# Sampled branch at the front: page scores and top-k rounds of the sampled rows ahead of the prompt's

## The chip, the cores and the metric

The kernel runs on one core of a Trainium2 chip. A core has five engines that run side by side and meet at semaphores: TensorE (PE in the profile, with its weight loads as PEld) for matrix products and transposes, VectorE (DVE), ScalarE (ACT), GpSimd (POOL) and SyncE (SP), which issues most of the DMA transfers. SBUF and PSUM are its memories. The metric is device time in microseconds for one execution, the median of the runs.

## The reference

One step of a one-layer decoder. `x_prompt` has 1024 tokens and `x_sample` has 64 (8 sequences of 8 new tokens, each with 4096 earlier keys in pages). Both go through one input projection. Group A is a gated chunk MLP (`ua`, `va`), group B is sparse attention: an indexer scores every key, the 256 best keys of each query are gathered, and softmax attention runs over those.

```python
xn = rmsnorm(x, norm1_g)
ua, va, q, k, v, iq, iw, ik = split(xn @ w_in)
a_out = gelu(ua) * (tril(w_s) @ headnorm(gelu(va)) + b_s)     # inside chunks of 128
scores[t, s] = sum_h iw[t, h] * relu(iq[t, h] . ik[s])        # the indexer
idx = top_k(where(admissible, scores, -1e30), 256)
b_out = softmax(q . k[idx] / 8 + rel_bias[bucket(dist)]) @ v[idx]
h = x + concat(a_out, b_out) @ w_o
y = final_norm(h + (silu(conv3(norm(h) @ w_gate)) * (norm(h) @ w_up)) @ w_down)
```

The keys of the sampled rows are the 4096 of the pages (`cache_idx_k`, `cache_k`, `cache_v` through `page_table`) and the 8 new ones.

## The kernel before

The program is written out by hand, engine by engine: each of the five engines has one block of code whose order is the order of its instructions, and semaphores (`s_...`) tie the blocks together. The tokens are nine tiles `t`: 0 to 7 of the prompt (128 rows each), and tile 8 (`NT`) with the 64 sampled rows. `w_in` is used in seven pieces `CHUNKS` (`small` for `iw` and `ik`, `iq`, `q`, `k`, `v`, `ua`, `va`), and an item (c, t) of `order` is one projection tile: eight matmuls of TensorE (L1472, in float32), then an evacuation by ScalarE, and for the first four pieces a transpose. Pieces of `w_in` go through a ring `wring` of two slots.

Stages in the order of the program:

1. All nine x tiles are loaded, normalised (root on POOL, scale and gain on VectorE at L1121 and L1127) and transposed; then `small` and `iq` are projected.
2. During `iq`, index scores are made: `index_dots(i)` on TensorE (L1507), ReLU on ScalarE (L942), weighted sums on VectorE (`index_scores(i)`, L1159 to L1168), for the prompt's tiles 2 to 7 and then for the sampled rows' own new keys.
3. `prompt_topk`: 32 rounds on VectorE over the six tiles (L1176 MAX8, L1179 MATCH_REPLACE8), each round taking the eight largest. In the same time TensorE scores the pages: 16 units `un` of 16 pages (`load_index_pages` on SP, L548; turns L1532, dots L1549, head sums L1553), with one or two projection tiles of `q`, `k` and `v` between units.
4. The sampled rows' 32 rounds on VectorE over 2112 scores (L1195 to L1201), then the pick: two half lists are merged and page rows computed (L1212 to L1245), turned by TensorE (L1591) and copied out (L1247 to L1249). Meanwhile `ua` and `va` are projected, POOL normalises the gate, and the chunk mix runs.
5. `sampled_bias` (L1256 to L1260), then the attention loop: 64 steps, each one prompt tile of one head (logits, softmax, values) and one sampled row r, whose keys POOL gathers into a ring `kv` of four slots (copy L803, gathers L806), whose products VectorE forms (L1285, L1299), and whose done mark `s_kd` lets POOL reuse the slot:

```python
if not first:
    pool.wait_ge(used, it * 4 + (s - 3))
```

6. Values of the sampled rows, output projection, and the conv FFN.

On VectorE stages 2 to 5 are one program, one behind the other:

```python
for i in range(2, NT + 1):
    index_scores(i)
prompt_topk(range(2, NT))
...
dve.wait_ge(s_cs, 2)
```

`s_cs` is raised when half of the page scores is copied out, so 2 means all.

## Time and profile before

| | us |
|---|---|
| median of 3 runs | 2387.38 |
| lowest, highest | 2385.24, 2394.17 |
| span of the profiled execution | 2395.2 |
| busy TensorE, VectorE, ScalarE, GpSimd | 1908.2, 1290.9, 547.2, 439.1 |

The profile shows one execution. Its span runs from the first to the last instruction; it is the profiled execution's own time as far as the profile has one, and it stands 7.8 us over the median of the runs. An engine's busy time is the sum of its instructions; the chain of waits and the stages in the section of rows tell which of it mattered.

### The profile page before, as it was taken

What the parts mean: (1) busy time and instruction counts of PE and PEld (TensorE: products, weight loads), DVE (VectorE), ACT (ScalarE), POOL (GpSimd) and SP (SyncE); (2) the same over time, 40 slices, a digit from 0 to 9 for tenths busy, and PEclk for the clock granted to TensorE, in tenths of its full rate; (3) what the DMA queues carried; (4) which work ended last, traced back from release to release, by engine and by line L of the source; (5) the groups of instructions that cost most, each with busy time, mean ns of one, the idle gap of its engine ahead of it and who ended that gap; (6) DMA issues with size and microseconds to landing.
All of it is one profiled execution on the core that took longest, in us unless ns stands there. A gap on an engine that the chain in (4) does not pass through costs nothing.

```text
span 2395.2 us, 23831 instructions
## 1 busy us (share of the span) xinstructions
PE 1908.2 (80%) x7856; PEld 1320.9 (55%) x7856; DVE 1290.9 (54%) x1803; ACT 547.2 (23%) x908; POOL 439.1 (18%) x684
## 2 busy tenths in 40 slices
PE   5998999999500057776765888599999999899997
PEld 5544444444200044454443322399999999887875
DVE  2138999999999855555666100423232323234444
ACT  2134222110200002221111010323232323233333
POOL 2000000006500023333334576000000000000000
PEclk6899999999755556677766899799999999999999
DMA  3101122130000054444435876111111111153533
GB/s 119 56 1 53 40 81 65 70 69 0 2 0 0 20 137 121 116 129 121 123 118 165 267 215 193 33 53 37 50 37 51 37 50 37 60 188 126 156 116 110
DMA packets 154702, 205.07 MB, mean 86 GB/s; under 512 B 57331, under 2 KB 105820, under 8 KB 154496
## 3 DMA queue, kind: packets, MB, share of 16 engines
q1 hardware_dynamic: 131376, 131.10, 18.1%
q0 software_dynamic: 22240, 72.12, 10.4%
q10 hardware_dynamic: 1024, 1.05, 0.1%
q8 instruction: 35, 0.57, 0.1%
q14 instruction: 27, 0.22, 0.0%
HBM read 187.26 MB, written 16.80 MB: 85 GB/s over the span
## 4 chain that ended last, share of the span: by engine, by line
PE 57%; issue 22%; POOL 9%; POOLq 5%; DVE 2%; ACT 2%; DMA 1%; SPq 1%; ACTq 0%; DVEq 0%
PE ps L1737 22%; PE ps L1472 15%; PE ps L1768 12%; POOLq L804 5%; POOL arena L826 4%; PE ps L1507 2%; PE ps L1549 1%; PE ps L1553 1%; PE ps L1684 1%; POOL arena L806 1%; POOL arena L772 1%; PE ps L1532 1%; ACT arena L942 1%; POOL arena L777 1%; DVE hT_part L1357 1%
## 5 line engine op out<-in xcount | busy, mean ns | idle before, releaser
L1737 PE MATMUL ps<-hT_part,ffn_weight_parts 128*128 128x364 f32 (+1 forms) x3168 | 529.9, 330 | 4.7 <-DVE ffn_weight_parts L1385 4.7
L1737 PEld LDWEIGHTS ps<-hT_part,ffn_weight_parts 128*128 128x128 f32 x3168 | 529.7, 189 | 4.9 <-issue 4.9
L1472 PE MATMUL ps<-arena 128*128 128x512 f32 (+3 forms) x1008 | 412.2, 571 | 6.8 <-ACT arena L903 3.6
L1472 PEld LDWEIGHTS ps<-arena 128*128 128x128 f32 (+1 forms) x1008 | 189.1, 206 | 219.1 <-issue 218.9
L1768 PE MATMUL ps<-w_down_parts,gated_parts 128*128 128x512 f32 (+1 forms) x1188 | 277.0, 396 | 15.0 <-DVE arena L1438 9.1
L1768 PEld LDWEIGHTS ps<-w_down_parts,gated_parts 128*128 128x128 f32 (+1 forms) x1188 | 220.5, 186 | 71.2 <-issue 16.0
L806 POOL DMA_INDIRECT arena<-in_cache_k,arena x128 | 140.4, 1097 | 273.2 <-issue 273.2
L1424 DVE TENSOR_TENSOR w_down_parts<-arena,w_down_parts 128x1024 fp32r<-128x1024 f32 x66 | 80.9, 1226 | 160.6 <-ACT gated_parts L1091 160.6
L1179 DVE MATCH_REPLACE8 arena<-arena 128x384 f32<-128x384 f32 (+2 forms) x192 | 165.7, 876 | 0.0
L1285 DVE SCALAR_TENSOR_TENSOR arena<-arena 128x1024 f32<-128x1024 f32 x64 | 78.4, 1225 | 161.8 <-DMA arena<-in_cache_k,arena 160.2
L1591 PE MATMUL ps<-arena 64*128 64x64 f32 x4 | 0.7, 325 | 206.4 <-DVE arena L1245 206.4
L1176 DVE MAX8 arena<-arena 128x8 f32<-128x384 f32 (+2 forms) x192 | 155.5, 879 | 9.9 <-issue 9.8
L1651 PE MATMUL ps<-arena 128*128 128x128 f32 x288 | 61.5, 359 | 115.4 <-ACT arena L1000 77.3
L1399 DVE TENSOR_SCALAR arena<-arena 128x1024 f32 (+3 forms) x44 | 22.8, 562 | 233.8 <-ACT arena L1066 233.8
L1000 ACT ACTIVATE arena<-arena 128x128 f32<-128x128 f32 (+3 forms) x64 | 49.6, 775 | 392.3 <-DVE arena L1295 392.3
L1684 PE MATMUL ps<-arena 128*128 128x512 f32 (+1 forms) x288 | 132.0, 613 | 0.0
L826 POOL DMA_INDIRECT arena<-in_cache_v,arena x128 | 123.4, 964 | 39.7 <-issue 35.3
L1651 PEld LDWEIGHTS ps<-arena 128*128 128x128 f32 x288 | 45.1, 184 | 136.2 <-ACT arena L1000 133.6
L1591 PEld LDWEIGHTS ps<-arena 64*128 64x128 f32 x4 | 0.5, 212 | 206.6 <-DVE arena L1245 206.6
L1089 ACT ACTIVATE w_down_parts<-arena 128x1024 fp32r<-128x1024 f32 x66 | 70.0, 1060 | 172.6 <-PE ps L1768 172.6
L1615 PE MATMUL ps<-arena 64*128 64x512 f32 (+2 forms) x192 | 106.5, 675 | 1.4 <-DVE arena L1260 1.4
L1343 DVE TENSOR_TENSOR arena<-ps,arena 128x1024 f32<-128x1024 f32 (+1 forms) x9 | 11.0, 1223 | 178.9 <-PE ps L1684 178.9
(238 smaller groups left out, 2218.9 us busy)
## 6 DMA issues: line engine op xcount, KB each, us to landing
arena<-in_w_down SPq DMA_DIRECT2D x66, 512.0 KB, 3.7
arena<-sampled_queries SPq DMA_DIRECT2D x64, 256.0 KB, 4.1
arena<-in_w_in SPq DMA_DIRECT2D x6, 2048.0 KB, 8.2
arena<-in_w_gate SPq DMA_DIRECT2D x22, 512.0 KB, 3.8
arena<-in_w_up SPq DMA_DIRECT2D x22, 512.0 KB, 3.9
arena<-in_cache_idx_k SPq DMA_DIRECT2D x256, 32.0 KB, 1.8
arena<-in_x_prompt SPq DMA_DIRECT2D x8, 512.0 KB, 4.5
arena<-in_w_o SPq DMA_DIRECT2D x2, 2048.0 KB, 14.0
```

What stands on the lines that cost most here:

```text
L804: nc.gpsimd.drain()
L806: pool.indirect_dma_start(out=kv[:, s, c * W:(c + 1) * W], out_offset=None, in_=cache[0].rearrange("n p h d -> (n p) (h d)"), in_offset=ba ...
L826: pool.indirect_dma_start(out=v_rows[4 * odd + j][:, c * W:(c + 1) * W], out_offset=None, in_=io["cache_v"][0].rearrange("n p h d -> (n p) ...
L1176: nc.vector.max(eight, sc)
L1179: nc.vector.match_replace(sc, eight, sc, TAKEN)
L1424: nc.vector.tensor_tensor(d_parts[:, s, 1, :], d_raw[:, raw_slot, :], d_parts[:, s, 0, :].bitcast(F32), ALU.subtract)
L1472: ins = nc.tensor.matmul(ps[0:r, bank_of(n), 0:width], xT[:, k, t * P:t * P + r], w[:, k, :], start=(k == 0), stop=(k == KD - 1))
L1615: nc.tensor.matmul(o[:, 0:e - a], qT[lo:lo + HD, h // 2, i * P:(i + 1) * P], kT[lo:lo + HD, h // 2, a:e], start=True, stop=True)
L1651: ins = nc.tensor.transpose(ps[:, 4 + g % 2, (k % 4) * P:(k % 4 + 1) * P], rb[:, m % 2, k * P:(k + 1) * P], ident)
L1684: ins = nc.tensor.matmul(ps[0:r, bank + half, :], mixT[:, k, t * P:t * P + r], wo[:, k, half * 512:(half + 1) * 512], start=(k == 0), stop ...
L1737: ins = nc.tensor.matmul(ps[:, 3 * w + g, 0:e - a], w_parts[w][:, i, k * P:(k + 1) * P], hT[j][k][:, a:e], start=(k + n == 0), stop=(k + n ...
L1768: ins = nc.tensor.matmul(ps[0:r, 2 * j + half, :], a_parts[:, s, x, j * P:j * P + r], d_parts[:, s, y, half * 512:(half + 1) * 512], start ...
```

## The change

The sampled rows' part of the indexer moves ahead of the prompt's. `order` begins with the sampled tile's `small` and `iq`; its x tile is loaded first, and pieces 0 and 1 of `w_in` are loaded ahead of the prompt's x tiles. The own-key scores and all 16 page units follow. In the page stage the other eight x tiles are loaded (six by ScalarE's queue), turned one behind each of the units 0 to 7 (`turn_x`), and the prompt's `small` tiles projected behind the units 8 to 15. Then TensorE projects `iq`, `q`, `k`, `v` without a break, while VectorE does the sampled rounds and the pick. TensorE turns the picked rows, then projects `va` (now ahead of `ua`) with the prompt's index dots between its tiles. VectorE scores the prompt, does the prompt's rounds, the bias and the attention loop. The page buffers move to the `kT` region and the pick's outputs to the `lists` region; the weights from `q` on are loaded after the last page.

```diff
 CHUNKS = [("small", 6 * W, H + HD), ("iq", 5 * W, W), ("q", 2 * W, W), ("k", 3 * W, W), ("v", 4 * W, W),
-          ("ua", 0, W), ("va", W, W)]
+          ("va", W, W), ("ua", 0, W)]
...
-        ikc = view("ikc", 2048).rearrange("p (s j e d) -> p s j e d", s=2, e=2, d=HD)
-        ikcT = view("ikc", 2048, 2048).rearrange("p (s n) -> p s n", s=2)
+        ikc = view("kT", 2048).rearrange("p (s j e d) -> p s j e d", s=2, e=2, d=HD)
+        ikcT = view("kT", 2048, 2048).rearrange("p (s n) -> p s n", s=2)
...
+        x_order = [NT] + list(range(NT))
+        x_at = {t: j for j, t in enumerate(x_order)}
+        order = [(0, NT), (1, NT)] + [(c, t) for c in (0, 1) for t in range(NT)]
+        order += [(c, t) for c in range(2, len(CHUNKS)) for t in range(TILES)]
+        item_at = {job: n for n, job in enumerate(order)}
...
+        after_chunk = [1 + max(n for n, (k, _) in enumerate(order) if k == c) for c in range(len(CHUNKS))]
+        tjob = [job for job in order if job[0] < 4]
+        tjob.insert(2, ("dup", NT))
         tjob_at = {job: i for i, job in enumerate(tjob)}
...
-        order = [(c, t) for c in range(len(CHUNKS)) for t in range(TILES)]
-        between = []
-        for un in range(2 * SB):
-            between.append(list(range(2 * TILES + 3 * un // 2, 2 * TILES + 3 * (un + 1) // 2)))
...
+        SMALL = range(2, 2 + NT)
+        score_at = {t: j for j, t in enumerate([NT] + list(range(2, NT)))}
...
-                if index and n >= TILES:
-                    index(n - TILES - 2)
+                if index and 2 <= order[n][1] < NT:
+                    index(order[n][1])
...
             def load_w(c):
                 _, c0, width = CHUNKS[c]
                 if c >= 2:
-                    sp.wait_ge(s_mm, n_of(c - 1, 0))
+                    sp.wait_ge(s_mm, after_chunk[c - 2])
...
+            sp.dma_start(xring[0:SROWS, 0, :], io["x_sample"].rearrange("b t d -> (b t) d")).then_inc(s_x[0], 16)
...
-            load_x(1)
-            load_x(2)
+            load_w(0)
+            load_w(1)
...
-            load_w(0)
-            load_w(1)
-            for t in range(3, TILES):
-                load_x(t)
-            load_w(2)
+            for j in (1, 2):
+                sp.dma_start(xring[:, j, :], io["x_prompt"][0, (j - 1) * P:j * P, :]).then_inc(s_x[j], 16)
             sp.wait_ge(s_pt, 16)
-            sp.wait_ge(s_xTp, TILES)
...
             load_index_pages(0, 0, True)
-            load_w(3)
...
             with sp.Fori(1, 4) as it:
                 load_index_pages(it, 0)
-            with sp.Fori(4, 6) as it:
+            sp.wait_ge(s_scm, 1)
+            sp.dma_start(scd[SROWS:P, HALF:SCORES], scn[0:SROWS, :]).then_inc(s_scn, 16)
+            sp.wait_ge(s_toev, 1)
+            sp.dma_start(toep_dram, toep_row[0:H, :].unsqueeze(1).to_broadcast([H, P, NEAR])).then_inc(s_tod, 16)
+            with sp.Fori(4, 8) as it:
                 load_index_pages(it, 1)
-            load_w(4)
-            with sp.Fori(6, 8) as it:
-                load_index_pages(it, 1)
-            sp.wait_ge(s_scm, NT - 1)
-            sp.dma_start(scd[SROWS:P, HALF:SCORES], scn[0:SROWS, :]).then_inc(s_scn, 16)
-            sp.wait_ge(s_ch, 4 * SB)
...
+            for c in range(2, 6):
+                load_w(c)
+            sp.wait_ge(s_list, 1)
+            sp.dma_start(val_b[0:SROWS, :], val[SROWS:P, :]).then_inc(s_move, 16)
+            sp.dma_start(pos_b[0:SROWS, :], pos[SROWS:P, :]).then_inc(s_move, 16)
+            sp.wait_ge(s_pick, 1)
+            sp.dma_start(dist_dram, turn_f[0:SROWS, :]).then_inc(s_di, 16)
+            load_w(6)
+            sp.wait_ge(s_scm, len(score_at))
             sp.dma_start(ws_in, io["w_s"][0].rearrange("h t s -> t h s")).then_inc(s_ws, 16)
-            for c in range(5, 7):
-                load_w(c)
...
-                if (c, t) == (4, NT - 1):
+            pool.wait_ge(s_scm, len(score_at))
+            for t in range(TILES):
+                r = rows_of(t)
+                if t == 4:
                     pool.wait_ge(s_wse, 1)
                     link(nc.gpsimd.affine_select(out=wsT, in_=wsT, compare_op=ALU.is_ge, fill=0.0, base=0,
                                                  pattern=[[0, H], [1, P]], channel_multiplier=-1))
                     nc.gpsimd.memset(wsd, 0.0).then_inc(s_wsc, 1)
-            for t in range(TILES):
-                r = rows_of(t)
-                pool.wait_ge(s_z, n_of(6, t) + 1)
+                pool.wait_ge(s_z, n_of(5, t) + 1)
...
-            run_items(range(2 * TILES), evacuate, evacuate_t, index_relus)
-            turn_last(2 * TILES - 1, evacuate_t)
-            index_relus(NT - 1)
+            run_items(range(2), evacuate, evacuate_t)
+            turn_last(1, evacuate_t)
             index_relus(NT)
-            m = (NT - 1) * H
-            act.wait_ge(s_sc, m)
+            act.wait_ge(s_sc, H)
...
-                run_items(between[un], evacuate, evacuate_t)
+                if un < 8:
+                    if un + 3 < TILES:
+                        act.wait_ge(s_xTp, un + 1)
+                        act.dma_start(xring[:, un % 3, :], io["x_prompt"][0, (un + 2) * P:(un + 3) * P, :]).then_inc(s_x[un % 3], 16)
+                    if 2 < un + 2 < TILES:
+                        square(un + 2)
+                else:
+                    run_items(range(un - 6, un - 5), evacuate, evacuate_t)
+            run_items(range(SMALL[-1] + 1, after_chunk[4]), evacuate, evacuate_t)
+            run_items(range(after_chunk[4], after_chunk[5]), evacuate, evacuate_t, index_relus)
+            run_items(range(after_chunk[5], after_chunk[5] + 3), evacuate, evacuate_t)
...
-            def scale(t):
+            def scale(j):
+                t = x_order[j]
                 r = rows_of(t)
-                dve.wait_ge(s_root, t + 1)
-                nc.vector.tensor_scalar(xring[0:r, t % 3, :], xring[0:r, t % 3, :], rstd[0:r, t:t + 1], None, ALU.mult).then_inc(s_xn, 1)
-            def gain(t):
+                dve.wait_ge(s_root, j + 1)
+                nc.vector.tensor_scalar(xring[0:r, j % 3, :], xring[0:r, j % 3, :], rstd[0:r, t:t + 1], None, ALU.mult).then_inc(s_xn, 1)
...
-            gain(TILES - 1)
+            scale(0)
+            scale(1)
+            gain(0)
...
-            for i in range(2, NT + 1):
-                index_scores(i)
-            prompt_topk(range(2, NT))
+            index_scores(NT)
+            for j in range(1, TILES):
+                if j + 1 < TILES:
+                    scale(j + 1)
+                gain(j)
...
-            own_hits = prod[rows, 0:ST * P].rearrange("p (t n) -> p t n", t=ST)
-            dve.wait_ge(s_mm, 7 * TILES)
+            own_hits = scd[rows, 0:ST * P].rearrange("p (t n) -> p t n", t=ST)
...
             nc.vector.drain().then_inc(s_nmT, 1)
+            for i in range(2, NT):
+                index_scores(i)
+            prompt_topk(range(2, NT))
...
+            def turn_x(j):
+                r = rows_of(x_order[j])
+                pe.wait_ge(s_xn, j + 1)
+                if j:
+                    pe.wait_ge(s_tev, tjob_at[("dup", NT)] + 1)
+                    pe.wait_ge(s_xT, j)
                 for c in range(KD):
...
+            turn_x(0)
 
             def project_tile(c, t):
...
-                pe.wait_ge(s_xT, t + 1)
-                if n >= 2:
-                    pe.wait_ge(s_z, n if FIRST_BETWEEN < n < AFTER else n - 1)
+                if n == SMALL[0]:
+                    pe.wait_ge(s_xT, TILES)
+                elif n in SMALL:
+                    pe.wait_ge(s_z, n)
+                elif n <= SMALL[-1] + 2:
+                    pe.wait_ge(s_xT, 1)
+                else:
+                    pe.wait_ge(s_z, n - 1)
                 if n == 0:
                     pe.wait_ge(s_col, 1)
+                if n == SMALL[-1] + 1:
+                    pe.wait_ge(s_cs, 2)
...
-            run_items(range(TILES + 1), project_tile, transpose_z)
+            run_items(range(2), project_tile, transpose_z)
+            turn_last(1, transpose_z)
...
-            run_items(range(TILES + 1, 2 * TILES), project_tile, transpose_z, index_dots)
-            turn_last(2 * TILES - 1, transpose_z)
-            index_dots(NT - 1)
             index_dots(NT)
-            m = (NT - 1) * H
-            pe.wait_ge(s_tev, 2 * TILES + 1)
+            pe.wait_ge(s_tev, tjob_at[("dup", NT)] + 1)
...
-                run_items(between[un], project_tile, transpose_z)
-            pe.wait_ge(s_cs, 2)
+                if un < 8:
+                    turn_x(un + 1)
+                else:
+                    run_items(range(un - 6, un - 5), project_tile, transpose_z)
+            run_items(range(SMALL[-1] + 1, after_chunk[4]), project_tile, transpose_z)
+            pe.wait_ge(s_pick, 2)
+            for k, src in enumerate((rows_f, turn_f)):
...
+            nc.tensor.transpose(ps[0:SROWS, 0, 2 * P:2 * P + SROWS], new_mask[0:SROWS, :], ident[0:SROWS, 0:SROWS]).then_inc(s_pickT, 1)
+            pe.wait_ge(s_nmT, 1)
+            run_items(range(after_chunk[4], after_chunk[5]), project_tile, transpose_z, index_dots)
+            run_items(range(after_chunk[5], after_chunk[5] + 3), project_tile, transpose_z)
...
-            pe.wait_ge(s_pick, 2)
             pe.wait_ge(s_am, TILES)
```

The new order on three engines, at the places that decide what is done when.

VectorE where the rounds change over. Before, behind the last tiles of the prompt's rounds (L1183) the sampled rounds begin:

```order
L1183 TENSOR_SCALAR arena<-arena 128x896
L1183 TENSOR_SCALAR arena<-arena 128x1024
L1194 UNCONDITIONAL_BRANCH [waits page_scores_evacuated,own_scores_moved,bias_by_distance_stored]
L1195 MAX arena<-arena 128x8
L1197 MAX_INDEX arena<-arena 128x8
L1198 ISA
L1198 COPY arena<-arena 128x8
L1200 MATCH_REPLACE arena<-arena 128x2112
L1201 ISA
L1201 COPY arena<-arena 128x8
L1194 REGISTER_ALU
L1194 COMPARE_AND_BRANCH
```

After the change the same loop begins behind the gains of the x tiles (L1129):

```order
L1129 TENSOR_TENSOR arena<-ps,arena 128x8x128 [waits xT_in_psum] x2
L1195 UNCONDITIONAL_BRANCH [waits page_scores_evacuated,own_scores_moved,bias_by_distance_stored]
L1196 MAX arena<-arena 128x8
L1198 MAX_INDEX arena<-arena 128x8
L1199 ISA
L1199 COPY arena<-arena 128x8
L1201 MATCH_REPLACE arena<-arena 128x2112
```

and the prompt's scoring follows the copies of the picked rows:

```order
L1245 TENSOR_SCALAR arena<-arena 64x64 [waits dve_step]
L1247 CAST arena<-ps 128x128 [waits picked_rows_turned]
L1248 COPY arena<-ps 128x128
L1249 COPY arena<-ps 64x64 [waits dve_step]
L1159 TENSOR_SCALAR arena<-arena 128x384 [waits dve_step,index_relu_done]
L1161 SCALAR_TENSOR_TENSOR arena<-arena 128x384 [waits index_relu_done,index_relu_used] x7
L1166 TENSOR_TENSOR arena<-arena 128x128 [waits masks_built,index_relu_used]
L1159 TENSOR_SCALAR arena<-arena 128x512 [waits index_relu_done,index_scores_masked]
```

The sampled rounds moved from behind the prompt's rounds to ahead of the prompt's scores; their wait for the page scores is the same.

SP at the front. Before, the page numbers (L442) are read after all x tiles and piece 2 of `w_in`:

```order
L507 DMA arena<-in_w_in 128x8x512
L501 DMA arena<-in_x_prompt 128x1024 [waits xT_in_psum] x5
L501 DMA arena<-in_x_sample 64x1024 [waits xT_in_psum]
L507 DMA arena<-in_w_in 128x8x512 [waits projection_done]
L442 TENSOR_LOAD ptab [waits xT_in_psum,page_table_loaded]
L442 ISA x16
L548 ISA
```

After the change they are read behind two x tiles of the prompt:

```order
L513 DMA arena<-in_c_sel 128x8
L502 DMA arena<-in_w_in 128x8x72
L502 DMA arena<-in_w_in 128x8x512
L517 DMA arena<-in_rel_bias 32x8
L517 DMA arena<-in_c_hot 32x384
L519 DMA arena<-in_x_prompt 128x1024 x2
L443 TENSOR_LOAD ptab [waits page_table_loaded]
L443 ISA x16
L529 ISA
```

The wait for the turned x tiles is gone from ahead of the pages; the remaining x tiles and later pieces moved behind.

TensorE where it turns the picked rows. Before, this stands behind the chunk mix (L1583) and ahead of the attention loop (L1615):

```order
L1583 MATMUL ps<-arena 128x128 [waits chunk_mlp_evacuated]
L1583 MATMUL ps<-arena 128x128 x3
L1583 MATMUL ps<-arena 128x64 [waits chunk_mlp_evacuated]
L1583 MATMUL ps<-arena 128x64 x3
L1591 MATMUL ps<-arena 128x64 [waits chunk_mlp_evacuated,picked_rows_ready]
L1591 MATMUL ps<-arena 128x64 x3
L1593 MATMUL ps<-arena 64x64
L1599 MATMUL ps<-arena 128x4x8 [waits buckets_reached,new_mask_turned]
L1599 MATMUL ps<-arena 128x4x8 x31
L1615 MATMUL ps<-arena 128x128 [waits masks_built,near_bias_loaded,slot_bias_evacuated]
```

After the change it stands behind the last tile of `v`, and `va` follows; the prompt's index dots (L1522) stand between the later tiles of `va`:

```order
L1487 MATMUL ps<-arena 64x512 [waits projection_evacuated,w_loaded0]
L1487 MATMUL ps<-arena 64x512 x7
L1576 MATMUL ps<-arena 128x64 [waits picked_rows_ready]
L1576 MATMUL ps<-arena 128x64 x3
L1578 MATMUL ps<-arena 64x64
L1487 MATMUL ps<-arena 128x512 [waits projection_evacuated,w_loaded1,new_mask_turned]
L1487 MATMUL ps<-arena 128x512 x7
```

The wait for the pick moved ahead of 18 projection tiles and the prompt's dots.

## Rows read from the trace of the kernel before

**Rows 1.** The page: its head and the busy shares.

```profile
span 2395.2 us, 23831 instructions
...
PE 1908.2 (80%) x7856; PEld 1320.9 (55%) x7856; DVE 1290.9 (54%) x1803; ACT 547.2 (23%) x908; POOL 439.1 (18%) x684
```

**Rows 2.** Busy time by stage: start and end, length, us per engine (instructions), clock, DMA.

```profile
core 0: us, PE busy (x) PEld busy (x) DVE busy (x) ACT busy (x) POOL busy (x), PEclk, DMA share, GB/s
0.00:208.60 208.60, 170.25 (x598) 100.44 (x599) 68.03 (x101) 63.78 (x131) 17.11 (x47) 0.83 0.19 61
208.60:547.50 338.90, 334.03 (x972) 147.77 (x971) 326.39 (x582) 69.20 (x105) 12.73 (x23) 0.99 0.24 61
547.50:803.80 256.30, 85.89 (x224) 37.51 (x222) 238.90 (x225) 18.06 (x35) 69.42 (x110) 0.66 0.00 1
803.80:875.30 71.50, 14.63 (x69) 14.28 (x69) 40.62 (x110) 2.36 (x2) 8.50 (x10) 0.50 0.37 91
```

**Rows 3.** Waits, 800 to 1290 us: who waited for whom, total us, times, longest.

```profile
POOL arena L806 <- issue: 273.2, 128, 5.2
...
PE ps L1591 <- DVE arena L1245: 206.4, 1, 206.4
```

**Rows 4.** VectorE in order of time: start, us, line, operation, idle time before.

```profile
547.54 2.35 DVE L1195 MAX8 arena<-arena 128x8 f32<-128x2112 f32 x1
...
803.60 0.16 DVE L1201 CAST arena<-arena 128x8 uint32 x1
...
857.57 2.35 DVE L1256 TENSOR_SCALAR arena<-arena 128x4096 f32<-128x4096 f32 x1 [4.83 <-DMA arena<-slot_distances]
...
875.26 1.22 DVE L1285 SCALAR_TENSOR_TENSOR arena<-arena 128x1024 f32<-128x1024 f32 x1
```

**Rows 5.** GpSimd in order of time, copies and gathers of sampled rows.

```profile
852.36 0.18 POOL L803 COPY arena<-arena 128x2 int32<-128x2 int32 x1 [212.99 <-DVE arena L1247]
...
879.10 0.68 POOL L803 COPY arena<-arena 128x2 int32 x1
...
1279.94 0.95 POOL L806 DMA_INDIRECT arena<-in_cache_k,arena  x1 [0.30 <-issue]
```

**Rows 6.** The chain that ended last, first 80 us: start, us, what.

```profile
14.31 8.79 DMA arena<-in_x_prompt
```

**Rows 7.** TensorE in order of time: tiles, then a page unit, then projections alone.

```profile
47.68 3.53 PE L1472 MATMUL ps<-arena 128*128 128x72 f32 x16
...
83.41 9.62 PE L1472 MATMUL ps<-arena 128*128 128x512 f32 x16 [3.24 <-issue]
...
211.23 1.94 PE L1532 MATMUL ps<-arena 128*128 128x128 f32 x8 [1.26 <-ACT arena L955]
213.10 2.73 PE L1549 MATMUL ps<-arena 64*64 64x512 f32 x8
215.77 1.98 PE L1553 MATMUL ps<-arena 128*128 128x512 f32 x4
...
465.93 145.19 PE L1472 MATMUL ps<-arena 128*128 128x512 f32 x336
```

**Rows 8.** SP in order of time, page transfers (the last row starts three passes later).

```profile
82.14 17.77 SPq L548 DMA_DIRECT2D arena<-in_cache_idx_k  x24
...
210.14 1.89 SPq L548 DMA_DIRECT2D arena<-in_cache_idx_k  x4
...
294.12 0.33 SPq L548 DMA_DIRECT2D arena<-in_cache_idx_k  x1
```

**Rows 9.** DMA issues by line: KB each, median us to landing.

```profile
arena<-in_cache_idx_k SPq DMA_DIRECT2D x256, 32.0 KB, 1.8
```

**Rows 10.** VectorE in order of time, first and last prompt scores.

```profile
116.78 0.42 DVE L1159 TENSOR_SCALAR arena<-arena 128x384 f32<-128x384 f32 x1 [33.47 <-ACT arena L942]
...
205.13 0.29 DVE L1166 TENSOR_TENSOR arena<-arena 128x128 f32<-128x128 f32 x1
```

**Rows 11.** One line, L1195: duration in ns, least, median, most.

```profile
L1195 DVE MAX8 arena<-arena x32: 2355/2361/2362, 547.5 to 796.3; 128x8 f32<-128x2112 f32 x32
```

More of the change, by code:

```diff
@@ L428, in run_items @@
                 item(*order[n])
-                if n and n != 2 * TILES:
+                if n not in (0, 2):
                     turn_last(n - 1, turned)
-                if index and n >= TILES:
-                    index(n - TILES - 2)
+                if index and 2 <= order[n][1] < NT:
+                    index(order[n][1])
         def turn_last(n, turned):
@@ L730, in _ @@
             link(nc.gpsimd.memset(qbd, 0.0))
-            for t in range(TILES):
-                pool.wait_ge(s_ssq, t + 1)
+            for j, t in enumerate(x_order):
+                pool.wait_ge(s_ssq, j + 1)
                 root(ssq, rstd, t)
@@ L892, in evacuate @@
                 if c < 5 and n >= 3:
-                    pc, pt = divmod(n - 3, TILES)
+                    pc, pt = order[n - 3]
                     if pc < 4:
@@ L1560, in _ @@
             ins.then_inc(s_wsp, 1)
-            run_items(range(AFTER, len(order)), project_tile, transpose_z)
+            run_items(range(after_chunk[5] + 3, len(order)), project_tile, transpose_z)
             pe.wait_ge(s_vn, TILES)
```

116 lines of the change are left out of this document (46 added, 70 removed).

## Prediction

> **What bounds the kernel now.** I read the page's head and busy shares first [rows 1]: no engine fills the span (TensorE 80%, VectorE 54%), so a mean names no bound, and I cut the span where VectorE changes its work [rows 2]. Four stages matter here. Up to 208.6 us the prompt is normalised, projected and scored. From 208.6 to 547.5 VectorE is busy 326.4 of 338.9 us with the 32 top-k rounds of the prompt's six tiles; TensorE works 334.0 us of it too, on page scores and projections, but hidden, since nothing on VectorE waits for it. From 547.5 to 803.8 VectorE does the 32 rounds of the sampled rows (238.9 of 256.3 us busy) while TensorE runs dry: it does 85.9 us of work at a mean granted clock of 0.66, and in the next stage the clock stands at 0.50, the 1.2 GHz level. The waits say who is waited for [rows 3]: TensorE sits 206.4 us in one wait for VectorE's last step of the pick (L1245). So from 208.6 to 875.3 the kernel is VectorE's chain, whatever the other engines do. The boundaries in that chain are first round of the sampled rows, last round, bias step, first key product [rows 4].
>
> From 875.3 to about 1287 the chain of waits is on POOL, which prepares the key gathers: their instructions show 273.2 us of "issue" before them and no wait for VectorE [rows 3]. Row 0's copy starts at 852.36, the last gather of row 63 ends at 1280.9 [rows 5], so 64 rows take 428.5 us, 6.7 each. The loop ends when POOL ends.
>
> **What the change does to that chain.** It is a reordering; the same rounds, scores and gathers are executed. The question is only what stands in front of VectorE's rounds in each order, and which of it is hidden. Before, the page scores (16 units of 16 pages) lay under the prompt's rounds for nothing. After, the sampled rounds come first, and they cannot start before the last page score: VectorE has only tile scales and gains to do beside the page stage. And the prompt's score stage, which stood in the front anyway, now stands between the pick and the prompt's rounds. I add the steps in order.
>
> *Front, to the first page turn: 45 us (38 to 60).* The sampled tile is projected with w_in pieces 0 and 1, now issued near 4 us. Before, an x tile queued right behind the same two pieces landed 8.8 us after its issue [rows 6]; the second x tile of the change stands behind them, issued near 6, so it lands near 15, and VectorE scales it ahead of the sampled tile's gain: 19. Then, as estimates, 3 for the small projection, 9.6 for the index-query tile at the low clock [rows 7], 7.5 for its copies, the head-sum weights and the Toeplitz row, 5.5 for the own-key scores, after which slot 0 is turned: 45.
>
> *Pages: 196 us (165 to 222).* Two units are in SBUF by then; 14 follow, and each new pair waits only for slots that are turned. What paces them is SP itself, which loads eight page numbers, issues eight transfers and repeats. In the loop of before, three passes (two units each) from 210.14 to 294.12 give 27.99 us per pass [rows 8]; a landing takes 1.8 us [rows 9]. TensorE's own work per unit is a turn of 1.94, dots of 2.73, sums of 1.98 and one x turn or small tile of at most 3.53 [rows 7], about 10 us, below SP's 14.0 even at the low clock. Four transfers issue in 1.89 [rows 8], so a pass is 15.1 of transfers and four loads of page numbers of 3.2. So 7 x 27.99, less the last load (3.2), plus about 1.2 for two other transfers in SP's program and 1.8 to land: 196. Bounds: SP without loop waits issued 24 pages in 17.77 us [rows 8], 23.7 per pass, 165 in all; if TensorE's units set the pace as they did with one and a half projection tiles in each (15.8 us, an estimate from the same stretch), 222.
>
> *Tail: 18 us.* After the last page: turn, dots of unit 14, ReLU, sums, small tile, dots, ReLU and sums of unit 15, copy out. With the prices above: 1.9 + 2.7 + 0.9 + 2.0 + 4 + 2.7 + 0.9 + 2.0 + 1.3. Sampled rounds start at 259.
>
> *Sampled rounds: 256.3 [rows 2]. Pick to the first gather copy: 852.36 - 803.8 = 48.6 [rows 4, 5].* Now 564. TensorE is not late for it: iq, q, k and v are 35 tiles of 6.91 (21 took 145.19 [rows 7]) and 26 transposes of about 0.6, 258 us from the same start, against 305. It then idles some 47 us; nothing queued behind this wait could run earlier, since the va tiles stand there.
>
> *First dots: 25.* Three va tiles, the first at 9.62 after the idle time, two at 6.91, then 1.5 to VectorE's first scoring. 589.
>
> *Prompt scores: 86.* Before, scoring ran from 116.78 to 205.42 [rows 10], 88.6, with five projection tiles between, as now; five z transposes, about 3, fall away. 675.
>
> *Prompt rounds: 338.9 [rows 2].* 1014. The rest of the projections (ua), the gate's normalisation on POOL and the chunk mixing need some 100 us and hide under them; their cover was the sampled rounds.
>
> *Bias: 875.26 - 857.57 = 17.7 [rows 4].* First key product at 1031, against 875.3: **156 us later.**
>
> *The gather loop: 0.* POOL may now fetch rows 0 to 3 early, but the ring has four slots and row 4 waits for row 0's products, which stand behind the prompt's rounds on VectorE. Before, row 4's copy began at 879.10 [rows 5], 3.8 after the first product; it will begin 3 to 4 after it again. After the loop nothing changes.
>
> Sum: 2395.2 + 156 = 2551 in the profiled execution's span; that execution is 7.8 us over the median of the runs, so 2387.4 + 156 = **2543**.
>
> **A rule weighed.** MAX8 in the sampled rounds took 2355 to 2362 ns in all 32 rounds [rows 11], although POOL was busy 69.4 us in that stage [rows 2], with the same gate arithmetic that will now run beside the prompt's rounds; so I charge nothing for the neighbour. The Trainium skill, page "SBUF — State Buffer", section "SBUF: two separate sides", says that VectorE and GpSimd share one port pair, held by one of them for a whole instruction while the other blocks. By that rule the rounds could lose as much as POOL works, and the sum would be 2612; the rows of the same instructions beside the same work show no such loss.
>
> **The rivals.**
> 1. *The page stage is short*, because TensorE no longer has projections between the units. For it: the units need only 10 us of TensorE. Against it: SP's rows, which are as slow where TensorE is not waited for. The change breaks even only if 14 units took 196 - 156 = 40 us, 2.9 each, when SP needs 7.6 for a unit's sixteen transfers alone; with a hidden page stage the time would be 2347, faster. 0.02.
> 2. *The gathers run under the prompt's rounds.* They would have to be 156/6.7 = 23 rows ahead to even out; the ring holds 4. At 23 rows 2387; 0.02.
> 3. *Less slow, 2400 to 2512:* pages and front both at their lower bounds, and the scores closer to VectorE's own work. 165 + 38 in place of 196 + 45 gives 2505. 0.07.
> 4. *Slower still, over 2585:* POOL's gate work blocks the rounds for the 69.4 us that it works [rows 2] (2612, 0.03), or pages paced by TensorE together with a front of 60 (2584 and more, 0.06).
>
> **How the numbers follow.** The forecast has 0.80: 2512 (pages near 170, front 40) to 2585 (pages at 222, front at 60). Under the signs: a measurement of this kernel can tell about 0.5%, 12 us, from no change. Slower 0.96 (cases 3 and 4 and the forecast), the same 0.02 (rival 2 near even), faster 0.02 (rival 1).
>
> **What would show it.** Sampled MAX8 rounds should start near 259 us with VectorE nearly idle from 50 on, and SP issuing pages without a break at 28 us per pass; the rounds should take 256 and 339 as before; TensorE should show one wait of about 47 us for the pick; the prompt's rounds should run from about 675 to 1014; the first key product should come near 1031 and POOL's gathers keep 6.7 us per row. The prediction is wrong if pages come faster than 12 us per unit, if gathers past row 3 run before the prompt's rounds end, or if either set of rounds changes its length.

## The result, and the profile after

The changed kernel takes 2566.4 us (median of 4 runs, 2562.0 to 2570.8) against 2386.3 for the kernel before on the same chip: 1.0748 of it, 95% interval 1.0723 to 1.0772, so 180 us slower. The forecast was 156 us slower, 2543, in a range of 2512 to 2585.

The page of the profile after, as in [rows 1]: the busy time is the same to within 4 us on each engine, and 7 us less in the weight loads (PEld).

```profile
span 2569.0 us, 23829 instructions
...
PE 1908.9 (74%) x7856; PEld 1314.0 (51%) x7856; DVE 1287.6 (50%) x1803; ACT 546.2 (21%) x908; POOL 437.2 (17%) x684
```

Busy time by stage, with the columns of [rows 2]. The stages are: front; page units; sampled rounds; pick and first projections of `va`; prompt scores; prompt rounds; bias; attention loop.

```profile
0.00:40.00 40.00, 16.68 (x76) 8.51 (x76) 8.04 (x30) 9.27 (x23) 6.42 (x26) 0.92 0.41 122
40.00:278.40 238.40, 130.30 (x520) 71.12 (x521) 15.03 (x19) 47.61 (x89) 9.04 (x20) 0.72 0.25 52
278.40:537.70 259.30, 252.96 (x666) 113.55 (x664) 235.56 (x224) 35.38 (x67) 11.65 (x22) 1.00 0.14 51
537.70:606.50 68.80, 24.80 (x57) 10.83 (x57) 36.87 (x106) 2.31 (x5) 0.00 (x0) 0.64 0.10 34
606.50:697.40 90.90, 84.08 (x244) 37.13 (x245) 45.25 (x54) 36.50 (x52) 0.02 (x1) 1.00 0.00 1
697.40:1036.60 339.20, 84.73 (x237) 37.75 (x235) 326.24 (x582) 21.24 (x38) 79.48 (x124) 0.63 0.09 22
1036.60:1054.30 17.70, 13.83 (x64) 13.73 (x64) 3.75 (x5) 0.00 (x0) 0.00 (x0) 0.50 0.00 1
1054.30:1454.70 400.40, 291.92 (x901) 185.57 (x901) 245.33 (x267) 83.09 (x154) 145.50 (x180) 0.70 0.41 121
```

The third and sixth rows are VectorE's two sets of rounds, nearly full. The second row is where the change put the page stage: 238.4 us in which VectorE works 15.0 and TensorE 130.3. The same chain on VectorE in order of time (it answers to [rows 4, 10]): first sampled round, last step of the rounds, copy of the picked rows, first prompt score, first prompt round, bias, its last step, first key product.

```profile
278.40 2.36 DVE L1196 MAX8 arena<-arena 128x8 f32<-128x2112 f32 x1 [103.52 <-ACT arena L958]
...
537.56 0.16 DVE L1202 CAST arena<-arena 128x8 uint32 x1
...
581.10 0.29 DVE L1247 CAST arena<-ps 128x128 int32<-128x128 f32 x1 [0.89 <-PE ps L1578]
...
606.50 0.42 DVE L1159 TENSOR_SCALAR arena<-arena 128x384 f32<-128x384 f32 x1 [24.66 <-ACT arena L933]
...
697.41 2.74 DVE L1176 MAX8 arena<-arena 128x8 f32<-128x384 f32 x4
...
1036.63 2.35 DVE L1260 TENSOR_SCALAR arena<-arena 128x4096 f32<-128x4096 f32 x1
...
1053.17 1.23 DVE L1264 TENSOR_TENSOR arena<-ps,arena 128x1024 f32<-128x1024 f32 x1 [13.95 <-PE ps L1616]
1054.31 1.22 DVE L1289 SCALAR_TENSOR_TENSOR arena<-arena 128x1024 f32<-128x1024 f32 x1
```

GpSimd's last gather, against that of [rows 5]:

```profile
1453.71 0.95 POOL L794 DMA_INDIRECT arena<-in_cache_k,arena  x1 [0.30 <-issue]
```

| step | forecast, us | measured, us |
|---|---|---|
| front, to the first page turn | 45 | 40.0 |
| pages and tail | 196 + 18 = 214 | 238.4 |
| sampled rounds | 256.3 | 259.3 |
| pick, to the copy of its rows | 48.6 | 43.7 |
| to the first prompt score | 25 | 25.1 |
| prompt scores | 86 | 90.9 |
| prompt rounds | 338.9 | 339.2 |
| bias, to the first key product | 17.7 | 17.7 |
| sum: first key product at | 1031 | 1054.3 |
| attention loop against before | 0 | -5.2 (400.4 for 405.6) |

So the first key product comes 179.0 us later than in [rows 4], the last gather 173.8 later than in [rows 5], and the spans differ by just that, 2569.0 - 2395.2. The medians differ by 6 more: the profiled execution of before lay 8.9 us over the median of the runs that it is compared with, that of after 2.6. One step carries the difference to the forecast, the pages, and one hole in it. TensorE, at the turns of the page units, with the idle time and what ended it in brackets; below it SP's issues in the same stretch:

```profile
126.02 1.97 PE L1544 MATMUL ps<-arena 128*128 128x128 f32 x8 [6.33 <-DMA arena<-in_cache_idx_k]
...
165.76 1.97 PE L1544 MATMUL ps<-arena 128*128 128x128 f32 x8 [32.50 <-DMA arena<-in_cache_idx_k]
```

```profile
125.53 0.87 SPq L542 DMA_DIRECT2D bias_by_distance<-arena  x1
133.04 24.62 SPq L529 DMA_DIRECT2D arena<-in_cache_idx_k  x8
```

The other units come 14.0 us apart and TensorE waits some 4 to 7 us in each; here it waits 32.5. On SP eight page transfers take 24.62 us to issue, where four took 1.89 in [rows 8]. Ahead of them stands L542, the write of the Toeplitz bias to DRAM (`toep_dram`, 1536 KB), one of the two transfers which the forecast charged with 1.2 us together.

### The profile page after: what moved, and what is told of

Read it like the earlier page. It is cut to its first block, busy times and chain, and to the rows that moved or that the text cites. A ratio compares the mean times of both kernels' runs of the same rounds, so it can differ in the third digit from the quotient of the medians.

```text
span 2569.0 us, 23829 instructions
## 1 busy us (share of the span) xinstructions
PE 1908.9 (74%) x7856; PEld 1314.0 (51%) x7856; DVE 1287.6 (50%) x1803; ACT 546.2 (21%) x908; POOL 437.2 (17%) x684
## 4 chain that ended last, share of the span: by engine, by line
PE 39%; DVE 25%; issue 15%; SPq 8%; POOL 6%; POOLq 5%; ACT 1%; DVEq 1%; DMA 1%; ACTq 0%
PE ps L1754 21%; PE ps L1785 11%; DVE arena L1179 7%; DVE arena L1176 5%; SPq L529 5%; POOLq L792 4%; POOL arena L814 4%; DVE arena L1198 3%; DVE arena L1201 3%; DVE arena L1196 3%; SPq L443 2%; PE ps L1487 2%; PE ps L1522 1%; PE ps L1701 1%; DVEq L1177 1%
## 5 line engine op out<-in xcount | busy, mean ns | idle before, releaser
L1487 PE MATMUL ps<-arena 128*128 128x512 f32 (+3 forms) x1008 | 399.0, 553 | 9.3 <-issue 8.5
L1487 PEld LDWEIGHTS ps<-arena 128*128 128x128 f32 (+1 forms) x1008 | 174.9, 187 | 213.7 <-issue 212.3
L1616 PE MATMUL ps<-arena 128*128 128x32 f32 x64 | 13.8, 401 | 252.1 <-DVE arena L1261 252.1
L1668 PE MATMUL ps<-arena 128*128 128x128 f32 x288 | 60.0, 352 | 111.7 <-ACT arena L999 73.2
L1616 PEld LDWEIGHTS ps<-arena 128*128 128x128 f32 x64 | 13.7, 333 | 252.2 <-issue 252.2
L1196 DVE MAX8 arena<-arena 128x8 f32<-128x2112 f32 x32 | 75.5, 2361 | 122.3 <-ACT arena L958 103.5
L1544 PE MATMUL ps<-arena 128*128 128x128 f32 x128 | 31.4, 427 | 108.5 <-DMA arena<-in_cache_idx_k 100.4
L1668 PEld LDWEIGHTS ps<-arena 128*128 128x128 f32 x288 | 44.3, 181 | 131.7 <-ACT arena L999 128.9
```

What stands on the lines that cost most here:

```text
L1196: nc.vector.max(m8, sc)
L1487: ins = nc.tensor.matmul(ps[0:r, bank_of(n), 0:width], xT[:, k, t * P:t * P + r], w[:, k, :], start=(k == 0), stop=(k == KD - 1))
L1668: ins = nc.tensor.transpose(ps[:, 4 + g % 2, (k % 4) * P:(k % 4 + 1) * P], rb[:, m % 2, k * P:(k + 1) * P], ident)
```

## The experiments

All times are medians. The stages up to the attention loop repeat to about 2 us from kernel to kernel where an edit does not touch them; what follows wanders by some 10 us from profile to profile, so each run is read by its stage first.

**1. The write on another queue.** In place of SP, GpSimd issues the Toeplitz write, behind the roots.

```diff
-            sp.dma_start(toep_dram, toep_row[0:H, :].unsqueeze(1).to_broadcast([H, P, NEAR])).then_inc(s_tod, 16)
...
+            pool.dma_start(toep_dram, toep_row[0:H, :].unsqueeze(1).to_broadcast([H, P, NEAR])).then_inc(s_tod, 16)
```

> Edit to the changed kernel: the write of the Toeplitz bias (bias_by_distance) goes from SP's queue, where it stands between two page passes, to GpSimd's queue, behind the roots of the x tiles. In the changed kernel six page transfers right behind this write take about 4.1 us each to issue instead of 0.33 and TensorE idles 32.5 us for them. Theory A (the write blocks SP's own queue): the 32.5 us hole shrinks to the usual 6, the sampled rounds start near 252 us instead of 278.4, time 2540 (2536 to 2545). Rival B (SP's change of loop or the move of the own scores makes the hole): rounds still at 278, 2566. Rival C (the write's bytes slow the transfers through the shared DMA engines whatever the queue): a hole of 10 to 26 us stays, 2550 to 2566.

Measured: 2568.4, ratio 1.0755 (1.0737 to 1.0773), the same as the change. Theory A fell. The hole is there in full, 35 us, and SP's page transfers still take 4.2 us each (four in 16.73) though the write is on another queue. TensorE's turn behind the hole, SP's issues, and the write among the transfers of 120 to 170 us (KB each, us to landing):

```profile
168.69 1.97 PE L1544 MATMUL ps<-arena 128*128 128x128 f32 x8 [35.16 <-DMA arena<-in_cache_idx_k]
```

```profile
136.35 16.73 SPq L529 DMA_DIRECT2D arena<-in_cache_idx_k  x4
```

```profile
bias_by_distance<-arena POOLq DMA_DIRECT2D x1, 1536.0 KB, 33.9
```

**2. The write early, on SP.** It is issued right behind the first 32 page transfers.

```diff
+            sp.wait_ge(s_toev, 1)
+            sp.dma_start(toep_dram, toep_row[0:H, :].unsqueeze(1).to_broadcast([H, P, NEAR])).then_inc(s_tod, 16)
             with sp.Fori(1, 4) as it:
                 load_index_pages(it, 0)
...
-            sp.wait_ge(s_toev, 1)
-            sp.dma_start(toep_dram, toep_row[0:H, :].unsqueeze(1).to_broadcast([H, P, NEAR])).then_inc(s_tod, 16)
```

> Edit to the changed kernel: the Toeplitz write stays on SP's queue but is issued ahead of the first loop of page passes, right behind the first 32 page transfers. Theory A (write blocks the queue): the hole of about 26 us moves to the first page units (TensorE waits for pages at about 50 to 85 us), none at 133; sampled rounds again near 278, time 2566. Rival B (change of loop): the hole stays at 133 to 166.

Measured: 2563.6 in one run. The hole went with the write: TensorE's turns, first behind the moved write and then at the old place:

```profile
80.33 1.97 PE L1544 MATMUL ps<-arena 128*128 128x128 f32 x8 [29.78 <-DMA arena<-in_cache_idx_k]
...
164.86 1.97 PE L1544 MATMUL ps<-arena 128*128 128x128 f32 x8 [5.98 <-DMA arena<-in_cache_idx_k]
```

That rules out SP's change of loop (rival B). It is the write, on whatever queue: rival C.

**3. The write late.** If the write is the cause, it must go where no page is loaded. `toep_row` moves to the region of the prompt's scores, and the write stands behind the fourth piece of `w_in`; VectorE's wait for it moves from the sampled rounds to the prompt's scores.

```diff
-        toep_row = view("lists", NEAR)
+        toep_row = view("score", NEAR)
...
                 load_w(c)
+                if c == 3:
+                    sp.wait_ge(s_toev, 1)
+                    sp.dma_start(toep_dram, toep_row[0:H, :].unsqueeze(1).to_broadcast([H, P, NEAR])).then_inc(s_tod, 16)
```

> Edit to the changed kernel: the Toeplitz row is kept in the region of the prompt's scores, which is free until the pick, and its write stays on SP's queue but stands behind the fourth piece of w_in, well behind the last page. Theory C (as the runs so far leave it: while the write is under way, 34 us, page transfers take about 4.1 us each to issue, on whichever queue): no hole between page units is longer than 8 us, the sampled rounds start near 252 us instead of 278.4, time 2540 (2536 to 2546). Rival G (the hole is not the write's own but that of the page stage as a whole, for instance a limit on the transfers of a queue): a hole of over 20 us stays and the time is 2560 to 2570.

Measured: 2541.8, ratio 1.0661 (1.0636 to 1.0686), 25 us under the change, so rival G fell too. TensorE at the old place of the hole, and VectorE's first sampled round, 26.3 us earlier:

```profile
139.57 1.97 PE L1545 MATMUL ps<-arena 128*128 128x128 f32 x8 [6.19 <-DMA arena<-in_cache_idx_k]
```

```profile
252.12 2.36 DVE L1196 MAX8 arena<-arena 128x8 f32<-128x2112 f32 x1 [103.43 <-ACT arena L959]
```

**4. The same bytes from sixteen rows.** Why does one write hold up transfers of other queues? The write stays at its place in the change, but is read from sixteen rows of SBUF, each head's row twice.

```diff
-            sp.dma_start(toep_dram, toep_row[0:H, :].unsqueeze(1).to_broadcast([H, P, NEAR])).then_inc(s_tod, 16)
+            sp.dma_start(toep_dram.rearrange("h (e p) n -> (h e) p n", e=2),
+                         toep_row[0:2 * H, :].unsqueeze(1).to_broadcast([2 * H, P // 2, NEAR])).then_inc(s_tod, 16)
```

> Edit to the changed kernel: the Toeplitz write stays on SP's queue between the two loops of page passes, with the same 1536 KB, but it is read from sixteen rows of SBUF (each head's row twice, 64 copies from each) instead of eight (128 copies from each); the front gains one small copy on VectorE (about 1 us). While the write from eight rows was under way the sixteen DMA engines were busy to 0.4 to 0.5. The Trainium skill, page DMA: Bandwidth & Descriptors, section Why a DMA increments its semaphore by 16 and not by 1, says that a transfer is split over as many engines, up to sixteen, as divide its outermost sizes: eight for eight rows, sixteen for sixteen. Theory L (the write fills half of the engines, and every page transfer, which uses all, waits for that half): the write ends in about half the time, the hole's 26 us shrink to 8 to 15, the sampled rounds start at 262 to 270, time 2550 (2546 to 2557). Rival M (the bytes written to DRAM or the 1024 separate rows set its time, not the number of engines): hole and time as before, 2564 to 2570.

Measured: 2541.6, ratio 1.0657 (1.0628 to 1.0687); the sampled rounds start at 264.5, 13.9 us earlier, as theory L has it, and rival M fell (the time came out 4 us below theory L's range, within what the rest of the kernel wanders). From 125 to 160 us the mean busy share of the sixteen DMA engines in forty slices, in tenths, first of the change and then of this run, and of this run the write's time to land:

```profile
DMA  2034444444445444454444544445444454445640
```

```profile
DMA  1299899899898988999932100122320000232210
...
bias_by_distance<-arena SPq DMA_DIRECT2D x1, 1536.0 KB, 17.3
```

With eight rows the engines are busy to 0.4 to 0.5 for some 31 us, with sixteen to 0.8 to 0.9 and more for some 16 (17.3 to landing). A mean does not tell eight full engines from sixteen half busy, but the single DMA packets in the two traces do. The write is 1024 packets of 1536 bytes, 0.215 us each in both runs, with at most eight of them open at once in the change and up to sixteen here. In the change, between 135 and 154 us, the packets of the page transfers come in five bursts of 64, some 4.2 us apart; one transfer is 128 packets. Another 704 start within 1.6 us as the write ends at 157.9. So the write had kept half of the engines full: one half of each page transfer was moved at once by the idle engines, and the other half waited for the write. By the rule of the Trainium skill that the expectation names (page "DMA: Bandwidth & Descriptors", section "Why a DMA increments its semaphore by 16 and not by 1") a transfer takes as many engines, up to sixteen, as divide the outermost sizes of both of its sides, and the trace agrees with eight and sixteen.

**5. Pages on two queues.** On top of the first experiment, ScalarE's queue issues half of each unit's pages from the third unit on.

```diff
-                    for e in range(2):
+                    for e in range(2 if first else 1):
...
+                if un + 3 < 2 * SB:
+                    load_second_half(un + 3)
```

> Edit: as the first run, and from the third unit on the second eight pages of every unit (their page numbers too) are issued by ScalarE's queue, three units ahead, in place of SP. Theory A (SP's issue paces the page stage, 14.0 us per unit): units come every 9.5 to 10.5 us, the sampled rounds start near 200 (195 to 210), time 2490 (2482 to 2500). Rival D (TensorE with its evacuations on ScalarE paces it, or the landing of transfers): units keep 13 to 14 us, rounds at 250, 2540.

Measured: 2497.3, ratio 1.0471 (1.0445 to 1.0497); sampled rounds from 199.0 on, 77.6 us earlier than in experiment 1. Theory A holds: SP paced the page stage. The units come 7.9 us apart ahead of the write and 8.5 behind it, faster than the 10 that I had set for TensorE. The write's hole is still in it, now on both issuing engines (five SP issues in 11.34 us, eight of ScalarE in 19.41 where its other units take 3.8 to 6.1):

```profile
131.71 11.34 SPq L529 DMA_DIRECT2D arena<-in_cache_idx_k  x5
```

```profile
109.04 19.41 ACTq L949 DMA_DIRECT2D arena<-in_cache_idx_k  x8
```

**6. The dots right behind the pick.** Six of nine `va` tiles go ahead of TensorE's wait for the pick, and no projection stands between the prompt's dots.

```diff
-            run_items(range(after_chunk[4], after_chunk[5]), project_tile, transpose_z, index_dots)
+            for i in range(2, NT):
+                index_dots(i)
+            run_items(range(after_chunk[4] + 6, after_chunk[5]), project_tile, transpose_z)
```

> Edit to the changed kernel: six of the nine va tiles are projected ahead of TensorE's wait for the pick (in its 49 us of idle time), and the prompt's index dots stand right behind the pick with no projection between them; three va tiles follow. Theory A (the prompt's scores lie open on VectorE's chain, and 24.7 us ahead of them and 36 us between them are va tiles): first prompt score near 583.5 instead of 606.5, prompt rounds start near 640 instead of 697.4, time 2509 (2505 to 2520). Rival E (what is moved comes back later, because va, ua, gate and chunk mix end later than the prompt's rounds hide): the start of the rounds is early but the first key product moves less, 2530 to 2566. Rival F (TensorE cold behind the wait, dots at 1.2 GHz pace the scores): rounds start near 655, 2524.

Measured: 2530.3, ratio 1.0602 (1.0584 to 1.0619), 36 us under the change; first score at 582.8, prompt rounds from 655.9 on, 41.5 us earlier where theory A had 57. Rival F has the rest. The first key product moves by the same 41.5 us, to 1012.8, so rival E fell. The stages of the dots, columns as above:

```profile
580.00:630.00 50.00, 45.01 (x99) 24.48 (x101) 25.07 (x37) 19.08 (x32) 0.00 (x0) 0.51 0.00 1
630.00:656.00 26.00, 24.19 (x71) 10.69 (x70) 20.76 (x22) 14.66 (x16) 0.15 (x1) 1.00 0.00 0
```

TensorE is busy 45.0 of 50 us at a granted clock of 0.51, the 1.2 GHz level, and VectorE waits for it; from 630 on the clock is 1.00, with the same dots up to 652. In the change, with tiles of `va` between the dots, it is 1.00 throughout (the fifth row of the stages).

**7. The bias under the rounds.** `sampled_bias` is cut in two and put behind rounds 16 and 20 of the prompt.

```diff
+                with dve.Fori(0, 16):
+                    one_round()
+                bias_reach()
+                with dve.Fori(0, 4):
+                    one_round()
+                bias_add()
```

> Edit to the changed kernel: sampled_bias alone moves into the prompt's rounds, its two halves behind rounds 16 and 20, so that TensorE's part lies under rounds; no key product moves. Theory: the 13.95 us in which VectorE waits for TensorE behind the rounds go, first key product 1040 instead of 1054.3, time 2552 (2548 to 2556). Rival: something else is as late at that place (mask, logits, query rows): 2566.

Measured: 2550.6, ratio 1.0682 (1.0659 to 1.0705), 16 us under the change. VectorE's first key product:

```profile
1039.12 1.23 DVE L1301 SCALAR_TENSOR_TENSOR arena<-arena 128x1024 f32<-128x1024 f32 x1
```

**8. Gathers under the prompt's rounds.** The ring of four slots turns only if VectorE forms products, so the products of rows 0 to 19 go into the rounds, with the bias.

```diff
+                with dve.Fori(0, 3) as it:
+                    for s in range(4):
+                        if s % 1 == 0:
+                            one_round()
+                        key_row(it, 0, s)
...
-                    r = h * NT + i
+                    r = h * NT + i + 20
+                    if r < SROWS:
```

> Edit to the changed kernel: sampled_bias and the key products of rows 0 to 19 move into the prompt's rounds (12 rounds, then 20 rounds with one row each), so that GpSimd's ring turns during the rounds; the attention loop takes rows 20 to 63 in its first 44 steps and none in the last 20. Theory H (the attention loop is paced by one row's gather per step, 6.25 us, and TensorE, ScalarE and VectorE alone need less, about 4.3 us a step from 292 us of TensorE in 400 us for 64 steps): rounds 51 to 60 us longer, no 14 us wait for the bias, loop 275 to 290 us instead of 400, time 2485 (2470 to 2505). Rival I (the loop's steps are as long without gathers): loop 380 to 400 us, time 2590 to 2605.

Measured: 2562.4, ratio 1.0742 (1.0722 to 1.0763): no gain over the change, and 12 us more than with the bias alone. The loop began 56 us behind the place where the rounds end in the change, bias included, as expected, but it took 362 and not 275 to 290. Its 44 steps with a row, and its 20 without:

```profile
1092.70:1358.90 266.20, 185.89 (x609) 120.06 (x610) 170.12 (x184) 56.25 (x105) 95.25 (x121) 0.74 0.42 125
1358.90:1455.00 96.10, 84.53 (x304) 55.99 (x304) 33.02 (x47) 28.85 (x53) 8.12 (x12) 0.78 0.09 25
```

A step with a row takes 6.05 us, one without 4.8: the loop is faster without gathers, so rival I falls, but my 4.3 was low, and the two limits were paid one behind the other. In the first stretch GpSimd paces (VectorE waits 94.3 us for gathered keys) and TensorE has time; in the second TensorE is busy 84.5 of 96.1 us, VectorE waits 55.4 us for it, and GpSimd has no key rows left.

**9. Everything together.** Late write, two queues, dots behind the pick, and 24 rows and the bias in the rounds (two rows in each of the last twelve).

> The changed kernel with the late Toeplitz write, the page transfers on two queues, six va tiles ahead of the pick's wait with the prompt's dots behind it, and bias and 24 rows' key products inside the prompt's rounds (20 rounds, then 12 with two rows each). Expected if the single effects add: sampled rounds start near 170, pick at 473, prompt rounds from 530 to 548 on, first attention step near 950, loop 250 to 290 us, time 2340 (2320 to 2375), below the kernel before at 2387. If theory H fails, about 2430 to 2460, slower than the kernel before.

Measured: 2441.5, ratio 1.0245 (1.022 to 1.027). That is the branch of the expectation in which theory H fails. The single gains up to the pick nearly added, sampled rounds from 177.6 on; the prompt's rounds began at 561.5 (dots at the low clock again), and the loop took 363.5 us, in two parts as in experiment 8:

```profile
971.50:1218.70 247.20, 174.26 (x562) 112.19 (x562) 151.29 (x168) 51.19 (x95) 86.73 (x110) 0.73 0.42 123
1218.70:1335.00 116.30, 97.15 (x358) 64.75 (x358) 42.49 (x55) 34.41 (x64) 8.13 (x12) 0.81 0.08 23
```

**10. The rows spread.** The same with 16 rows in the rounds, the other 48 spread over 60 of the loop's 64 steps, and a seventh `va` tile ahead of the pick.

```diff
+        row_at, taken = {}, 16
+        for m in range(H * NT):
+            row_at[m] = None
+            if taken < SROWS and (m + 1) * 48 // 60 > m * 48 // 60:
+                row_at[m] = taken
+                taken += 1
```

> The kernel of the run with everything in it, with three numbers changed: 16 rows' products (not 24) lie in the prompt's rounds; the other 48 are spread over the first 60 steps of the attention loop instead of one in each of its first 40; and seven va tiles (not six) stand ahead of the pick's wait. In that run 40 steps with a row took 6.1 us each and 24 steps without one 4.8: gathers waited first, then TensorE and VectorE alone. Theory J (the two limits were paid one behind the other): rounds 21 us shorter, loop 305 to 320 us instead of 361, so span 2360 to 2375 where it was 2439.5, time 2368 (2350 to 2380), 0.3 to 1.5% below the kernel before; if the seventh tile also keeps TensorE's clock at its upper level behind the wait, the scores take 20 us less and the time is near 2350. Rival K (a step that takes a row lasts 6 us whatever stands around it): loop 345 to 365 us, time 2415 to 2425.

Measured: 2359.4 (2348.1 to 2369.1, 6 runs), ratio 0.9875, interval 0.9842 to 0.9908: 27 us faster than the kernel before, clear of the noise but small, 1.25%, and 207 faster than the change. The six executions fall into two groups, 2348 to 2351 with a mean granted clock of 0.872 to 0.876 and 2367 to 2369 with 0.861 to 0.866, and the median lies between them; the profile is of the second group. Theory J holds, the loop takes 311 us:

```profile
500.00:520.00 20.00, 18.45 (x45) 11.73 (x43) 10.93 (x15) 7.37 (x12) 0.00 (x0) 0.50 0.00 1
...
540.00:562.00 22.00, 20.54 (x58) 8.93 (x58) 17.81 (x18) 12.29 (x14) 0.61 (x1) 1.00 0.00 1
...
949.00:1260.00 311.00, 259.27 (x920) 171.00 (x920) 213.26 (x238) 85.36 (x159) 119.75 (x146) 0.76 0.44 126
```

The last row shows both limits met in one stretch (TensorE busy 259.3, GpSimd 119.8 of 311). The first shows that in this execution the seventh tile did not help the dots: TensorE waited only 0.86 us for the pick, and the clock stood at 0.50 from 486 to 537 us all the same; the same dots then ran at 1.00 (second row, up to 558). Whether it helped in the three shorter executions the profile does not show. They are some 18 us shorter at a higher mean clock, and the expectation gave 20 us for dots at the upper level; so this may be what divides the groups, which is not shown.

## Why the prediction was right, and where it missed

*What bounds the kernel, and what stands in front of what.* Right. Both sets of rounds kept their length to within 3 us, nothing hid the page stage, and the prompt's scores stood open between pick and rounds.

*Front, 45.* 40.0; I had charged low-clock prices, and the granted clock of the first 40 us is 0.92. The two projections took 10.2 us for my 12.6, the own-key dots and scores 3.4 for 5.5.

*Pages, 196.* The pace was right: outside the hole, units 14.0 us apart and TensorE waiting in each, and experiment 5 shows that SP was the pace. The step that missed is the term "plus about 1.2 for two other transfers in SP's program": one of the two cost 26 us (experiments 1 to 4). I had priced its issue, which took 0.87 us, and not the DMA engines that it fills. In the kernel before, no page transfer stood behind it, so no row there showed the cost, and I gave the term no upper bound. That the range held is luck: its bound for another cause, TensorE as the pace, allowed 26 us too, and TensorE did not set the pace. "SP issuing pages without a break" and a first sampled round near 259 us did not come true for the same reason. Without the hole, experiment 3 has that round at 252.1.

*Sampled rounds, 256.3.* 259.3; VectorE is busy 3.3 us less, and the rest is longer idle time between its instructions, whose cause stays open. *Pick, 48.6.* 43.7, as VectorE's wait for the moved half lists fell from 7.8 to 2.9 us.

*Prompt scores, 86.* 90.9; the three microseconds that I took off for the transposes were not saved: the stage took 2.3 us more than before. Each of the six tiles' first score waited, through ScalarE's ReLU, for TensorE's dots:

```profile
DVE arena L1159 <- ACT arena L933: 60.5, 6, 24.7
...
PE ps L1576 <- DVE arena L1245: 48.9, 1, 48.9
```

The second row is the wait for the pick, 48.9 us, forecast as 47.

*Prompt rounds, 338.9, and the rule weighed.* 339.2, with GpSimd busy 79.5 us beside them; so the 69 us of rival 4 were not paid. Where the neighbour shows is in the copies of the sampled rounds, which had GpSimd beside them before and not now. Groups by line, count, busy us and mean ns, before and after:

```profile
L1201 DVE CAST arena<-arena 128x8 uint32 x32 | 6.8, 214 | 0.0
L1198 DVE COPY arena<-arena 128x8 f32 x32 | 6.6, 205 | 0.0
```

```profile
L1202 DVE CAST arena<-arena 128x8 uint32 x32 | 5.2, 163 | 0.0
L1199 DVE COPY arena<-arena 128x8 f32 x32 | 4.9, 153 | 0.0
```

CAST and COPY fall from 214 and 205 ns to 163 and 153, some 3 us in all; MAX8 stays at 2361. The trace of before has both prices in it: up to 645 us, while GpSimd works, CAST takes 315 and COPY 293 ns, and from there on, with GpSimd idle, 161 and 152. The section of the Trainium skill that I weighed (page "SBUF — State Buffer", "SBUF: two separate sides") names for VectorE only operations in a two-port mode or with two inputs in SBUF. MAX8 kept its time beside GpSimd, so a price on whole rounds took the rule too far.

*Bias, 17.7, and the loop, 0.* 17.7, and 5.2 us less. Rows 0 to 3 were fetched early and row 4's copy began at 1057.62, 3.3 us behind the first key product, as I had said. That they saved the 5.2 us is not shown: 4.8 of it lie in the 60 rows behind them (6.6 us a row in place of 6.7), and the stretch wanders by more than that.

*Rival 2, gathers under the rounds.* Right that the ring allows four rows. More than four do not pay by themselves (experiment 8); they paid in experiment 10, where the loop's remaining rows are spread.

## What to carry to other kernels

When work is moved out from under a cover, what stands beside it moves too: list every transfer that is newly queued among the moved ones, and price it by the DMA engines it occupies until it lands, not by its issue. A transfer read from few rows can hold up all others at half the DMA engines' load. Such a write belongs where nothing waits; over sixteen rows it still cost some 12 us here. Two limits cost their maximum only if they are met in the same steps, and their sum if one stretch has all of the one and the next all of the other.

## What the runs showed of the hardware

A write of 1536 KB from eight rows of SBUF took 33.9 us to land (experiment 1) and held page transfers on SP's and ScalarE's queues, four in 16.73 us and eight in 19.41 (experiments 1 and 5), on whichever queue it was itself; from sixteen rows it took 17.3. TensorE's granted clock was 0.50 to 0.51 for some 50 us while it ran only the prompt's dots, behind a wait of 7.5 us (experiment 6) and of 0.86 (experiment 10), and 1.00 where projection tiles stood between them. Behind those 50 us it rose to 1.00 with the same dots and no projection, so the dots alone do not keep it down; what made it fall and rise stays open. The stretch behind the first key product took between 1504 and 1515 us in the profiles of the change and of experiments 3, 6 and 7, with the same instructions; what makes it wander stays open.
